# Search steps through PSUM, per-mixer norm instructions and moved modulation sums in a streaming-encoder layer on 8 cores

**Profile.** The page is one execution under the profiler, slowest core; times in us unless marked ns, Lnnn a source line. Parts: engine busy times, 40 slices in busy tenths (PEclk is TensorE's granted clock), DMA queues, the critical chain, the costliest instruction groups (busy, mean ns, idle before and its releaser), DMA issues.

```text
span 380.8 us, 5244 instructions; the slowest of 8 cores (371.9 to 380.8 us)
## 1 busy us (share of the span) xinstructions
PE 307.9 (81%) x1858; PEld 262.3 (69%) x1858; DVE 279.2 (73%) x446; ACT 237.2 (62%) x430; POOL 203.9 (54%) x137
## 2 busy tenths in 40 slices
PE   3436998888398998994399949386999999999992
PEld 1034664437297997674399949285999999999981
DVE  0667834899994998999977632957689777667774
ACT  2757875930985899842279662275777874545553
POOL 2035755972799957799895651916277210222200
PEclk9999889999599989998599987978988888888997
DMA  7999996779300199945019672977797999887001
GB/s 188 319 344 342 336 303 193 242 222 378 116 1 2 21 257 281 395 154 220 2 55 330 223 246 90 339 265 273 226 375 268 307 307 332 297 289 258 0 3 55
DMA packets 26860, 84.26 MB, mean 221 GB/s; under 512 B 3993, under 2 KB 6689, under 8 KB 26834
## 3 DMA queue, kind: packets, MB, share of 16 engines
q1 hardware_dynamic: 22400, 69.48, 54.6%
q10 hardware_dynamic: 4434, 14.45, 11.2%
HBM read 83.35 MB, written 0.56 MB: 220 GB/s over the span
## 4 chain that ended last, share of the span: by engine, by line
PE 52%; DVE 20%; ACT 9%; issue 7%; POOL 6%; DMA 4%; ACTq 1%; SPq 1%; DVEq 0%; POOLq 0%
PE ps L1808 12%; PE ps L1755 8%; PE ps L1459 5%; DMA h<-in_x 4%; PE ps L1778 3%; PE ps L1779 3%; PE ps L1780 3%; PE ps L1538 3%; POOL side L547 3%; ACT side L738 2%; DVE verdicts L1123 2%; PE ps L1477 2%; PE ps L1709 2%; POOL rank_t L592 1%; PE ps L1658 1%
## 5 line engine op out<-in xcount | busy, mean ns | idle before, releaser
L547 POOL TENSOR_TENSOR side<-side,cond 128x1024 f32<-128x1024 f32 x32 | 83.5, 2633 | 27.9 <-DMA side<-in_w 27.6
L738 ACT ACTIVATE side<-side 128x1024 f32<-128x1024 f32 x32 | 33.7, 1052 | 28.6 <-POOL side L547 26.2
L671 POOL TENSOR_TENSOR gate_lo<-more_slots,gate_hi 128x1024 fp32r<-128x1024 f32 x5 | 12.4, 2483 | 36.7 <-ACT gate_hi L950 36.7
L975 ACT ACTIVATE conv<-ps,conv_w 128x128 f32<-128x128 f32 x22 | 10.1, 457 | 32.0 <-DVE ps L1336 32.0
L671 POOL TENSOR_TENSOR gate_lo<-ring,gate_hi 128x1024 fp32r<-128x1024 f32 x5 | 12.9, 2574 | 31.4 <-ACT gate_hi L950 31.4
L1755 PE MATMUL ps<-gate_hi,h_hi 128*128 128x256 f32 x88 | 26.3, 299 | 0.0
L1755 PE MATMUL ps<-gate_lo,h_hi 128*128 128x256 f32 x88 | 26.2, 298 | 0.0
L1755 PE MATMUL ps<-gate_hi,h_lo 128*128 128x256 f32 x88 | 26.1, 297 | 0.0
L1360 DVE TENSOR_TENSOR down_lo<-ring,down_hi 128x1024 fp32r<-128x1024 f32 x10 | 19.9, 1992 | 4.4 <-ACT down_hi L995 4.4
L1808 PE MATMUL ps<-h,more_slots 128*128 128x130 f32 x112 | 17.1, 321 | 6.8 <-ACT h L965 6.8
L1778 PE MATMUL ps<-down_hi,act_hi 128*128 128x512 f32 x42 | 20.2, 480 | 2.7 <-DVE act_lo L1355 2.7
(11 more groups left out here) (359 smaller groups left out, 978.5 us busy)
## 6 DMA issues: line engine op xcount, KB each, us to landing
ring<-in_w SPq DMA_DIRECT2D x46, 512.0 KB, 7.1
side<-in_w ACTq DMA_DIRECT2D x27, 512.0 KB, 4.9
spare<-in_w SPq DMA_DIRECT2D x23, 512.0 KB, 8.1
more_slots<-in_w SPq DMA_DIRECT2D x21, 512.0 KB, 6.5
h<-in_x SPq DMA_DIRECT2D x4, 1024.0 KB, 13.2
side<-in_w SPq DMA_DIRECT2D x7, 512.0 KB, 20.0
ring<-in_w SPq DMA_DIRECT2D x3, 1024.0 KB, 21.9
more_slots<-in_w SPq DMA_DIRECT2D x2, 1024.0 KB, 22.3
```

The costliest lines, as they stand in the source:

```text
L547: pool.tensor_tensor(slot(unit), slot(unit), cond[:], ALU.mult).then_inc(ada_weighted, 1)
L671: pool.tensor_tensor(r(gate_lo[u][:, 1]), slot(("gate", 2 * p + 1)), gate_hi[u][:, 1], ALU.subtract).then_inc(gate_low_odd, 1)
L738: act.activation(t, t, ACT.Copy, accum_out=ada[:, c:c + 1]).then_inc(ada_rest_summed, 1)
```

**Timings so far.**

- time, median of 2 runs: 381.44 us (380.81 to 382.07)
- profiled execution: 382.6 us; slowest core's span 380.8 us, cores 371.9 to 380.8 us
- busy: PE 307.9 us (81%), DVE 279.2 (73%), ACT 237.2 (62%), POOL 203.9 (54%)
- chain that ended last: PE 52%, DVE 20%, ACT 9%, issue 7%, POOL 6%, DMA 4%
- stretch 164 to 184 us: DVE busy 19.68 of 20 us, POOL 19.84, PE 11.99, DMA share 0.43
- stretch 184 to 200 us: PE busy 12.50 of 16 us at granted clock 0.76, DMA share 0.10
- stretch 240 to 250 us: DVE busy 9.86 of 10 us, PE 2.95, DMA share 1.01 at 360 GB/s
- stretch 250 to 366 us (MLP): PE busy 112.57 of 116 us at granted clock 0.85, DMA share 0.74 at 253 GB/s

**Reference program.**

```python
mod = cond @ w_ada[l] + b_ada[l]                       # 1024 x 6144 product
sh1, sc1, g1, sh2, sc2, g2 = split(mod, 6)
h = rms_norm(x, norm1_g[l]) * (1.0 + sc1) + sh1
z = h @ w_in[l]
ya = gmlp_mixer(za, ...)                               # mixer 0
yb = dsa_mixer(zq, zk, zv, zqi, zki, zwi, ...)         # mixer 1: indexer score, top_k(score, 256), attention
yc = pool_mixer(zc, ...)                               # mixer 2
yd = swa_mixer(zdq, zdk, zdv, ...)                     # mixer 3
y = _rms(jnp.stack([ya, yb, yc, yd], axis=2)).reshape(bsz, seq, D_MIX) * mix_out_g[l]
x = x + g1 * (y @ w_out[l])
h = rms_norm(x, norm2_g[l]) * (1.0 + sc2) + sh2
x = x + g2 * conv_glu(h, ffn_w_up[l], ffn_conv_w[l], ffn_conv_b[l], ffn_w_down[l])
return rms_norm(x, final_g)
```

**Change tried.** The tie scan and the passes behind it use a 128x1024 area of PSUM (`place_ps`) in place of the SBUF tiles `run` and `equal`, so that each has one operand in SBUF and one in PSUM. The two multiplications by `sign` become tensor-scalar instructions with two operations. The scaling of y by its 1/rms becomes one tensor-scalar instruction for each mixer and half in place of a tensor-tensor instruction with a broadcast operand. The sums `mod` for g1, sh2, sc2 and the scale of the second norm are made in one block behind the first halo features; the scale is one instruction instead of two. The second norm's 1/rms is written to PSUM. On GpSimd two products of `w_ada` tiles (14 and 15) come behind the pooling; on ScalarE the sums are placed anew: two of them, not six, stand between the last y root and the features of tiles 0 and 1.

```diff
--- before.py
+++ after.py
@@ -164,7 +164,6 @@
         gate_lo = [at("gate_lo_0", [P, 2, D], ki_at)]
 
 
-        run = at("run", [P, S], place[0])
         versus = at("versus", [P, 2, HK], place[0], BF16)
         ki = new("ki", [P, S])
         pt = at("pt", [P, KD, P], place[0])
@@ -231,7 +230,6 @@
         vn = new("vn", [P, 2, W])
         zc = new("zc", [P, 2, ZC])
         root2 = at("root2", [P, L], place[0])
-        rms2 = at("rms2", [P, L], place[0] + 544)
         win = new("win", [P, 2, ZC])
         pool_halo = new("pool_halo", [P, 2, P])
 
@@ -636,10 +634,10 @@
             for hd in range(HEADS):
                 pool.wait_ge(logits_out, hd + 1)
                 pool.tensor_tensor(logit[:, hd], logit[:, hd], backwards(bias[:, hd]), ALU.add).then_inc(logits_biased, 1)
-            ada_products(11, 16)
+            ada_products(11, 14)
 
             pool.wait_ge(unit_out, OUT["c"])
-            pool.wait_ge(ada_weighted, 16)
+            pool.wait_ge(ada_weighted, 14)
             pool.wait_ge(logits_biased, HEADS)
             c0 = ZC - L
             for t in range(2):
@@ -661,7 +659,7 @@
                 plink(pool.tensor_copy(pool_halo[:, t, P - HALO:], zc[:, t, c0:c0 + HALO]))
             pool.sem_inc(pool_ready, 1)
 
-            for j in range(16, LATE):
+            for j in range(14, LATE):
                 ada_product(j)
 
             rest = list(range(LATE, len(ADA_REST)))
@@ -832,9 +830,8 @@
             ada_sums(FIRST_SUMS + 3, FIRST_SUMS + 4)
             copy_out("dv", dv[:], bank(4, 0, W).rearrange("p (t c) -> p t c", c=P))
             rank(KD + 4, HB)
-            ada_sums(8, 9)
             copy_out("q1", q[:], ps[:, 1].rearrange("p (t c) -> p t c", t=2)[:, :, 0:L])
-            ada_sums(9, 10)
+            ada_sums(8, 10)
 
             def logits_copied(hd):
                 act.wait_ge(logits_done, hd + 1)
@@ -924,19 +921,21 @@
             squares(2, ((1, 2), (0, 2)))
             mixer_roots(slice(2, 4), 4)
             turned_out(3)
-            ada_sums(15, 18)
+            ada_sums(15, 19)
             squares(3, ((0, 1),))
             act.wait_ge(y_turned, 1)
             for g in range(4, KD):
                 features_out(g, bank(3, P * (g - 4), P))
+            ada_sums(19, 20)
             squares(4, ((0, 0), (1, 0)))
             mixer_roots(slice(0, 1), 7)
             squares(5, ((1, 1),))
             mixer_roots(slice(1, 2), 8)
-            ada_sums(18, LATE)
+            ada_sums(20, 22)
             act.wait_ge(y_turned, 3)
             for g in range(2):
                 features_out(g, bank(3, P * g, P))
+            ada_sums(22, LATE)
             act.wait_ge(y_turned, 5)
             for g in range(2, 4):
                 features_out(g, bank(5, P * (g - 2), P))
@@ -1196,17 +1195,19 @@
             search(low_half, 0, 0)
             dve.tensor_copy(bound[:].bitcast(I16)[:, 1:2], bound_high[:])
             vlink(dve.tensor_copy(bound[:].bitcast(U16)[:, 0:1], trial[:]))
-            vlink(dve.tensor_tensor(bound[:], bound[:], sign[:], ALU.mult))
-            vlink(dve.tensor_scalar(score[:], score[:], sign[:], None, ALU.mult))
+            vlink(dve.tensor_scalar(bound[:], bound[:], sign[:], 0.0, ALU.mult, ALU.add))
+            vlink(dve.tensor_scalar(score[:], score[:], sign[:], 0.0, ALU.mult, ALU.add))
 
             count_keys(score[:], bound[:], ALU.is_gt)
             vlink(dve.tensor_scalar(wanted[:], found[:], -1.0, float(TOPK), ALU.mult, ALU.add))
             vlink(dve.tensor_scalar(equal[:], score[:], bound[:], None, ALU.is_equal))
-            dve.wait_ge(keys_ranked, 2 * HB - 1)
-            vlink(dve.tensor_tensor_scan(run[:], equal[:], score[:], 0.0, ALU.add, ALU.bypass))
-            vlink(dve.scalar_tensor_tensor(out=equal[:], in0=run[:], scalar=wanted[:], in1=equal[:], op0=ALU.is_le, op1=ALU.mult))
-            vlink(dve.scalar_tensor_tensor(out=score[:], in0=score[:], scalar=bound[:], in1=equal[:], op0=ALU.is_le, op1=ALU.subtract))
-            vlink(dve.tensor_tensor(score[:], score[:], barred[:], ALU.max))
+
+            dve.wait_ge(logits_out, 3)
+            place_ps = pair(0)
+            vlink(dve.tensor_tensor_scan(place_ps, equal[:], place_ps, 0.0, ALU.add, ALU.bypass))
+            vlink(dve.scalar_tensor_tensor(out=place_ps, in0=place_ps, scalar=wanted[:], in1=equal[:], op0=ALU.is_le, op1=ALU.mult))
+            vlink(dve.scalar_tensor_tensor(out=place_ps, in0=score[:], scalar=bound[:], in1=place_ps, op0=ALU.is_le, op1=ALU.subtract))
+            vlink(dve.tensor_tensor(score[:], place_ps, barred[:], ALU.max))
 
             def mask(hd):
                 dve.wait_ge(logits_biased, hd + 1)
@@ -1255,14 +1256,13 @@
 
             def norm_mixers(mixers, roots):
                 dve.wait_ge(y_root_ready, roots)
-                parts = "p (m c) -> p m c"
                 rec = y_rec[:].rearrange("p (b m) -> p b m", m=4)[:, :, mixers]
                 vlink(dve.reciprocal(rec, y_root[:].rearrange("p (b m) -> p b m", m=4)[:, :, mixers]))
                 for b in (1, 0):
-                    rows = y[:, b].rearrange(parts, m=4)[:, mixers]
-                    scales = y_rec[:, 4 * b + mixers.start:4 * b + mixers.stop]
-                    dve.tensor_tensor(rows, rows, scales.unsqueeze(2).to_broadcast([P, mixers.stop - mixers.start, W]),
-                                      ALU.mult).then_inc(y_scaled, 1)
+                    for m in range(mixers.start, mixers.stop):
+                        rows = y[:, b, W * m:W * m + W]
+                        ins = dve.tensor_scalar(rows, rows, y_rec[:, 4 * b + m:4 * b + m + 1], 0.0, ALU.mult, ALU.add)
+                    ins.then_inc(y_scaled, 1)
 
             def halo_features(tiles, src, turned):
                 n = tiles.stop - tiles.start
@@ -1301,6 +1301,12 @@
             norm_mixers(slice(0, 1), 2)
             norm_mixers(slice(1, 2), 3)
             halo_features(slice(0, 2), bank(4, 0, HALO * 2), 4)
+
+
+            dve.wait_ge(ada_rest_summed, LATE)
+            vlink(dve.tensor_tensor(mod[:, 2 * KD:5 * KD], ada[:, 2 * KD:5 * KD], b_ada[:, 2 * KD:5 * KD], ALU.add))
+            vlink(dve.scalar_tensor_tensor(out=scale_g[:, 1], in0=mod[:, 4 * KD:5 * KD], scalar=1.0, in1=norm_g[:, 1],
+                                           op0=ALU.add, op1=ALU.mult))
             halo_features(slice(2, 4), bank(4, 0, HALO * 2), 6)
 
 
@@ -1313,21 +1319,15 @@
 
 
             dve.wait_ge(x_loc_loaded, 16)
-            dve.wait_ge(ada_rest_summed, KD)
-            vlink(dve.tensor_tensor(mod[:, 2 * KD:3 * KD], ada[:, 2 * KD:3 * KD], b_ada[:, 2 * KD:3 * KD], ALU.add))
             for g in range(KD):
                 dve.wait_ge(unit_done, PE_AT["out", g | 1] + 1)
                 dve.scalar_tensor_tensor(out=x2[:, g], in0=bank(OUT_BANKS[g], W * (g % 2), L), scalar=mod[:, 2 * KD + g:2 * KD + g + 1],
                                          in1=x_loc[:, g], op0=ALU.mult, op1=ALU.add).then_inc(residual_added, 1)
 
-            dve.wait_ge(ada_rest_summed, LATE)
-            vlink(dve.tensor_tensor(mod[:, 3 * KD:5 * KD], ada[:, 3 * KD:5 * KD], b_ada[:, 3 * KD:5 * KD], ALU.add))
-            vlink(dve.tensor_scalar(scale_g[:, 1], mod[:, 4 * KD:5 * KD], 1.0, None, ALU.add))
-            vlink(dve.tensor_tensor(scale_g[:, 1], scale_g[:, 1], norm_g[:, 1], ALU.mult))
             dve.wait_ge(root2_ready, 1)
-            vlink(dve.reciprocal(rms2[:], root2[:]))
+            vlink(dve.reciprocal(bank(4, 0, L), root2[:]))
             for g in range(KD):
-                dve.scalar_tensor_tensor(out=h2[:, g], in0=x2[:, g], scalar=scale_g[:, 1, g:g + 1], in1=rms2[:],
+                dve.scalar_tensor_tensor(out=h2[:, g], in0=x2[:, g], scalar=scale_g[:, 1, g:g + 1], in1=bank(4, 0, L),
                                          op0=ALU.mult, op1=ALU.mult).then_inc(norm2_scaled, 1)
 
 
```

**Estimate beforehand.** A serial chain through VectorE and ScalarE was taken to bound up to about 250 us, then TensorE the MLP. Terms 8.3 + 0.5 + 4.5 + 2.3 + 3.9 = 19.5 us, less 2.5; 381.4 - 17 gives 364.4, predicted 364.5 us, range 358 to 371.

**Outcome.** The edit saved 3.7% of the run time.

The changed kernel takes 367.93 us (median; 364.78 to 369.67) beside 381.78 us of the kernel before (378.10 to 382.92). The ratio is 0.9634, with a 95% interval of 0.9593 to 0.9675: 12 to 16 us less, 13.9 us in the middle. The forecast was 364.5 us.

What follows compares the result with a forecast made beforehand.

Steps and rivals of the forecast that it cites:

- Search passes: End of the search: scan and three VectorE passes stop waiting for GpSimd once in PSUM; 8.3 us in all.
- Multiplications by sign: The two multiplications by sign on VectorE were thought to keep their wait; no gain counted.
- y's norm: The y norm's new form may or may not wait less; nothing counted.
- Half a microsecond of TensorE clock: TensorE's idle stretch before the attention shrinks, which may give 0.5 us of clock.
- one delay from the moved products: Product 14, now behind the pooling, may hold ScalarE about 1 us.
- The sums: Features of turned y were copied out behind six sums, 222.90 to 227.46 us; with two, 4.5 us go.
- Mod sum and scale: Mod sum leaves the path ahead of x2, 2.3 us; second reciprocal no longer starts behind the scale, 3.4 us.
- Half a microsecond of the reciprocal: Second norm's reciprocal: perhaps 0.5 us of its 0.97 us go.
- the forecast's own operand rule: VectorE waits for GpSimd whenever both its operands lie in SBUF; PSUM forms escape the wait.
- The 2.5 us taken off for ScalarE's delay and for the MLP: Deducted from 19.5 us: product 14 may hold ScalarE; the MLP starts sooner, with denser TensorE whose clock may fall.
- the clock of 0.75: Strongest way to end slower: MLP granted 0.75, not 0.85, or waiting for weights; costs 15 us or more.

**Why the prediction was right in its main terms and 3.4 us too low.**

The forecast was 364.5 us, a gain of 17 us; 367.93 us and 13.9 us were measured. The main cause of the gain is that VectorE's waits for GpSimd left the serial chain: the scan and three passes at the end of the search went from 14.15 to 6.24 us, the small sums and scales ahead of x2 and of the second reciprocal gave 2.3 and 2.9 us more, and the scalings behind that reciprocal 1.1 us. The second cause is ScalarE's queue: with four sums of 1.56 us fewer ahead of it, the copy of features 0 and 1 came 4.0 us sooner after the halo product in the median. About 5 us were given back between the start of the halo logits and the halo product.

- *Search passes, forecast 8.3 us, measured 7.9 us.* The reading was that VectorE waits for GpSimd if both tensor operands lie in SBUF. It holds: with only these four instructions changed, each kept its PSUM time (2.29, 1.29, 1.29 and 1.22 us) beside the same five products, and the whole kernel took 0.984 of the time before; put back to SBUF in the changed kernel, those beside products took 4.32, 3.20 and 3.25 us, and the one after their end 1.22 us. The Trainium skill, page "SBUF — State Buffer", section "Who interferes with whom", says the same: an instruction of VectorE with two SBUF inputs contends with a GpSimd instruction that reads SBUF, one with at most one SBUF input, outside the two-port modes, does not. The trace agrees, for scan and scalar-tensor-tensor too. The size was off by 0.4 us, two of the passes through PSUM taking 1.29 and not 1.2 us.
- *Multiplications by sign, forecast to keep their wait.* They did: the long one took 2.86 us on the slowest core beside GpSimd, against 2.81 us before. A second operation in a tensor-scalar does not free it. So with y's norm, for which the forecast counted nothing: on that core two instructions for mixer 0 took 3.58 us beside GpSimd's products, and four for mixers 2 and 3 took 1.14 us with GpSimd idle. These instructions have one tensor operand and a scalar column, so the rule of two tensor operands does not cover them; why they wait is not shown.
- *Half a microsecond of TensorE clock, forecast as a gain.* This step failed, with the wrong sign. TensorE, now ready sooner than ScalarE's copy of vn, idled up to 3.44 us; five of eight cores then ran at 1.2 GHz, and the stretch to the halo product grew by 3.1 us. With ScalarE's sum of tile 14 moved behind that copy the wait fell to 1.06 us or less, and another wait of up to 1.31 us stood behind it. The copy is late for one of two reasons. On six cores it is the longer masks: on the slowest core vn was copied 20.2 us after the start of the halo logits, 18.1 us in the kernel before, while TensorE was free after 17.8 us. On the two cores that waited longest, 3.44 us, the masks kept 12.7 us and ScalarE waited 1.45 us for GpSimd's product 14, which now comes behind the pooling. In the run with the search back in SBUF, where the masks kept 12.6 us, no core waited more than 0.9 us for vn. The Trainium skill, page "TensorE: Matmul & The Clock Gate", section "Part 1: The HAM clock gate (the "warmup" mystery)", describes this gate with two states that activity opens; the granted clock of 0.50 after the idle and of 1.00 on a core that idled 1.22 us agrees.
- *The masks, not in the forecast.* It named one delay from the moved products, about 1 us on ScalarE. That came true on two of eight cores (6.80 instead of 5.24 us from mask to vn), on seven cores in the run with ScalarE's sums in their old order and on five in the run with the mod sums put back, so it is as common as the other delay. What the forecast missed is that a search that ends 8 us sooner brings the masks, whose two operands lie in SBUF, beside GpSimd's products: from 12.8 to 14.8 us on the other six cores. With the search back in SBUF they took 12.6 us. With products 14 and 15 ahead of the pooling no core had the ScalarE delay, the masks took 13.9 us, and six cores kept TensorE's clock.
- *The sums, forecast 4.5 us, measured 4.0 us in that stretch.* With the sums back in their old order the stretch was 15.3 us again, TensorE waited 4.5 to 5.4 us for the features instead of 0.3 to 0.4 us, and the ratio to the kernel before was 0.972. The forecast left out that TensorE keeps more of its clock through the shorter wait, which gave 1.9 us more in the next stretch. The 4.0 us are partly luck: another run with the same program up to there showed 14.2 us for this stretch, not 11.3 us.
- *Mod sum and scale, forecast 2.3 and 3.4 us; measured 2.3 and 2.9 us.* The reciprocal now starts within 0.04 us of the root, so the 3.45 us behind it went; but x2, which starts sooner, now waits for its last projections, and from the first x2 to the root it takes 3.98 us (up to 5.06 us on two cores), not 3.47 us. In time, putting this part back alone cost 2.2 us by the ratios, of 5.3 us by its stretches, with an interval wide enough for both. One give-back is in the trace, the low part of h, which on three of eight cores now waits for GpSimd's late products (up to 2.9 against 1.2 us).
- *Half a microsecond of the reciprocal, forecast from PSUM.* This step failed as it was put: the reciprocal, which reads one tensor, took 0.97 us before and after. The gain came one instruction later and was larger. The eight scalings of h2 read the reciprocal and x2, and took 3.24 us with both in SBUF beside the end of a GpSimd product; with the reciprocal in PSUM they took 2.17 us, also in the run where the mod sums were put back and GpSimd's product ended at the same point. That is the forecast's own operand rule, 1.1 us of it, where it did not look. Then TensorE's first halo product of the MLP, behind a wait of 2.4 and not 6.8 us, ran at a granted clock of 0.54 to 1.00 and not 0.50 to 0.53, and VectorE could start on it after 2.5 to 3.6 us and not 3.8 us. Together they are behind the 1.7 us by which the stretch to the first gated product shrank in the median.
- *The 2.5 us taken off for ScalarE's delay and for the MLP.* The delay is told above. The MLP gave back 0.6 us; its granted clock was 0.88 in the mean of the cores, 0.89 before, so the clock of 0.75 that was named as the way to end slower did not come, and on the slowest core TensorE had no wait for weights there. About 5 us had to be taken off, between the halo logits and the halo product, and the gains not forecast (1.9 us of clock, 1.1 us of scalings and what TensorE gained behind them) made up for more than half. That the total came within 3.4 us is in part this balance.

The parts don't add up one by one. Put back alone, the search cost 0.6% of the time, the sums 0.9%, the mod block 0.6%; together they are worth 3.7%. From the scan to the first gated product the profiled executions say something else: 8.2, 9.5 and 6.7 us longer in the mean for the three parts, 24.4 us, where all of the change together is worth 15.3 us. The ratios come from more than one chip, and their intervals overlap; the profiles are one execution each. So neither the order of the parts nor their worth is settled. A likely reason is that each wait that leaves the chain moves the next instruction to where GpSimd or ScalarE stands, so that a part's worth depends on the others; no run tests it.

**What to carry to other kernels.**

Where VectorE and GpSimd run side by side on the chain, look at VectorE's instructions of one shape: if those with two SBUF operands end just after GpSimd's instructions while others keep a fixed time, put one operand in PSUM, or move tiny ones to where GpSimd is idle (a 128x8 addition took 2.3 us in one place and 0.18 us in the other). Look too at the instructions that read a result, not only at the one that writes it: a reciprocal gained nothing from PSUM, its eight readers 1.1 us. Then ask which SBUF pair arrives next beside GpSimd, and whether TensorE will come to idle for another engine: 8 us saved on VectorE were 3 us after the masks and the halo product. A queue of small bookkeeping instructions ahead of a copy that TensorE waits for costs its own length and the clock behind it.

**What the runs showed that was not expected.**

- The scan ran in place in PSUM, 1024 columns in 2.30 us, against 1.29 us for the passes. The Trainium skill, page "DVE: opcode table, instruction layouts, handler registers and perf-mode slots", section "6. Datapath and trigger behaviour", has the built-in scan at half throughput; the ratio of 1.8 here agrees roughly.
- GpSimd gains as well when VectorE's second operand leaves SBUF: five products took 12.5 us beside the PSUM passes, 16.4 us beside the SBUF passes.
- Either side may wait, and it seems that the one that arrives second does; this was not tested by itself. Where `h_lo` found the products not yet ended, it took either 1.2 to 1.35 us, with GpSimd's four products at 10.3 us (five cores), or 2.6 to 2.9 us, with the four at 9.3 us (three cores).
